# First loads of a hybrid decoder layer divided between two DMA queues

## Chip, cores and metric

The kernel runs on all 8 cores of one Trainium2 chip, each with an eighth of the sequence. The metric is the device time of the slowest core in microseconds. Before the change it is 130.37 us, the median of 3 runs (130.28 to 130.66).

## The reference

```
xn   = rms_norm(x, norm_g)
proj = xn @ w_in                       # (2048 x 1024) @ (1024 x 3328), fp32
q, k, v, g_attn, b_gate, c_gate, h_in, g_conv = split(proj)
attn = sliding_window_sink_attention(rope(q), rope(k), v, sinks)   # window 128, 8 Q heads, 2 KV heads
y_attn = attn * silu(g_attn)
y_conv = b_gate * conv3(c_gate * h_in) * silu(g_conv)
out  = rms_norm(x + concat(y_attn, y_conv) @ w_out, final_g)
```

## The kernel before

Each core has 256 rows of its own and 128 rows ahead of them (W = 384 columns of the transposed x, three tiles of 128). The model dimension of 1024 is cut into 8 slices of 128, called k. Every fp32 operand of a product is split in a high part, written by ScalarE as a rounded copy, and a low part, the remainder, written by VectorE; a product is then three matmul passes (high by high, low by high, high by low).

The work around the change is the **feed**. Before anything else, Q, K and V are accumulated over k in PSUM: `feed(k)` on TensorE takes x's slice k (`x[:, k]`, 192 KB), the K|V columns of the weights for that k (128 KB in 256 pieces of 512 bytes) and the Q columns (256 KB in 512 pieces of 512 bytes). So x comes in 128 pieces of 1536 bytes for a k. SyncE (SP) issues the three loads of a k one behind the other in the order x, K|V, Q (L339, L340, L342), for k = 0 to 7, then the full weight tiles from item 6 (G[0]) on (L335). ScalarE issues the 4 KB of `g_in` (L548) as its first instruction, then loads the table of Exp (L550).

The order of each engine is written out by hand. ScalarE runs for each k `split_feed(k)`: x_hi = x times g_in (L427), the high part of K|V (L432; for k = 0 VectorE does it, L681), the high part of Q (L434). Between them stand the squares of x for the norm, two k at a time: `square_x(i)` (L447) reads x of k = 2i and 2i + 1. `square_x(0)` stands between `split_feed(0)` and `split_feed(1)`. VectorE's `split_feed(k)` writes x_lo (L676) and the low parts (L685, L690). TensorE's `feed(k)` runs K|V matmuls (L1084, onto ps_t and ps_o) and Q matmuls (L1091, onto ps_s), each group behind the wait for its operands; ahead of feed(0) stand ten warm-up matmuls on zeros (L1249). In feed(1) the order is K|V high, Q high, K|V and Q with x_lo, K|V low, Q low.

Behind feed(6) the sums of squares are taken (L1148), and behind feed(7) come the products of the other projections, in the order of a list (`product`, L1126, from G[0]), with the attention between them, and at the end the output products (L1215). `split_feed` reuses four buffers (`RING`).

Of the kernel before, what the change touches and what calls it, by code (L numbers as in the profile page):

```python
# [24 lines left out]
P = 128  # L25
# [19 lines left out]
KT = D_MODEL // P  # L45
# [15 lines left out]
QC = 4 * P  # L61
# [29 lines left out]
ROPE_AFTER = 6  # L91
SMALL_AFTER = 8
G_FIN_AFTER = 25

WARM_UP = 10

# [5 lines left out]
def hybrid_layer(nc, x_t, x_own, g_in_t, w_items, sinks, taps_t, g_final, rope, halo_bias, out):  # L102

    with ExitStack() as ctx:
        def sb(name, shape, dt=F32):
            return ctx.enter_context(nc.sbuf_tensor(name, shape, dt))
# [4 lines left out]
        def sem(name):  # L111
            return ctx.enter_context(nc.semaphore(name))

        def flat(buf):
            return buf[:, :, :].rearrange("p k t -> p (k t)")
# [11 lines left out]
        feed_raw = flat(w_raw)[:, 0:KT * FC].rearrange("p (k c) -> p k c", k=KT)  # L127
# [30 lines left out]
        g_in = sb("g_in", [P, KT])  # L158
# [45 lines left out]
        kv_in = [sem(f"kv_in{k}") for k in range(KT)]  # L204
        q_in = [sem(f"q_in{k}") for k in range(KT)]
        w_in_sbuf = [sem(f"w_in_sbuf{i}") for i in range(RAW)]
        g_in_in = sem("g_in_in")
# [111 lines left out]
        def tile_of(item):  # L319
            return MIX_TILE["A" if item[0] == "A" else "B", item[1]]  # L320

        block = ctx.enter_context(nc.Block())

        @block.sync
        def _(sp):
            def load_w(j):
                slot = j % RAW
                if FEED <= j - RAW:
                    sp.wait_ge(w_lo, j - RAW - FEED + 1)
                elif slot < FEED:  # L330

                    k = min(KT - 1, ((slot + 1) * D_MODEL - 1) // FC)
                    sp.wait_ge(q_lo_done, k + 1)
                    sp.wait_ge(kv_lo_done, k + 1)
                sp.dma_start(w_raw[:, slot], w_items[j]).then_inc(w_in_sbuf[slot], 16)  # L335

            for k in range(KT):
                rows = slice(k * P, (k + 1) * P)
                sp.dma_start(x[:, k], x_t[:, k]).then_inc(x_in[k], 16)  # L339
                sp.dma_start(feed_raw[:, k, QC:].rearrange("p (j c) -> p j c", c=P),  # L340
                             w_items[4:6, :, rows].rearrange("j p c -> p j c")).then_inc(kv_in[k], 16)
                sp.dma_start(feed_raw[:, k, 0:QC].rearrange("p (j c) -> p j c", c=P),  # L342
                             w_items[0:4, :, rows].rearrange("j p c -> p j c")).then_inc(q_in[k], 16)
            for j in range(FEED, N):
                load_w(j)
                if j == ROPE_AFTER:
                    sp.dma_start(rope_raw, rope[0:ROT_DIM]).then_inc(rope_in, 16)
                if j == ROWS_AFTER:
                    sp.dma_start(h[:, :, :], x_own.rearrange("b p d -> p b d")).then_inc(x_own_in, 16)
                if j == SMALL_AFTER:  # L350
                    sp.dma_start(sink[:, :], sinks.partition_broadcast(P)).then_inc(consts_in, 16)
                    sp.dma_start(taps[:, :, :], taps_t).then_inc(consts_in, 16)
                    sp.dma_start(before_bias[:, :], halo_bias).then_inc(consts_in, 16)
                if j == G_FIN_AFTER:

                    sp.wait_ge(x_lo_done, KT)
                    sp.wait_ge(squared, KT // 2)
                    sp.dma_start(g_fin, g_final.partition_broadcast(P)).then_inc(g_fin_in, 16)

            for i in PARTS_OF[0]:  # L360
                b, c0, c1 = PARTS[i]
                sp.wait_ge(finished, i + 1)
                sp.dma_start(out[b, :, c0:c1], h[:, b, c0:c1]).then_inc(stored, 16)
            sp.wait_ge(finished, len(PARTS_OF[0]) + 1)
            sp.dma_start(out[1, :, BY_ACT:], h[:, 1, BY_ACT:]).then_inc(stored, 16)
            sp.wait_ge(stored, 16 * 4)
# [55 lines left out]
        def _(act):  # L422
            def split_feed(k):
                if k == 0:
                    act.wait_ge(g_in_in, 16)
                act.wait_ge(x_in[k], 16)
                act.activation(x_hi[:, k], x[:, k], ACT.Copy, scale=g_in[:, k:k + 1]).then_inc(x_hi_done, 1)  # L427
                if k >= RING:
                    act.wait_ge(fed, k - RING + 1)
                if k:  # L430
                    act.wait_ge(kv_in[k], 16)
                    act.activation(feed_split[:, k % RING, 0, QC:], feed_raw[:, k, QC:], ACT.Copy).then_inc(kv_hi_done, 1)  # L432
                act.wait_ge(q_in[k], 16)
                act.activation(feed_split[:, k % RING, 0, 0:QC], feed_raw[:, k, 0:QC], ACT.Copy).then_inc(q_hi_done, 1)  # L434
# [9 lines left out]
            def square_x(i):  # L444
                for k in (2 * i, 2 * i + 1):
                    act.wait_ge(x_in[k], 16)
                act.activation(squares[i].rearrange("p (k t) -> p k t", k=2), x[:, 2 * i:2 * i + 2], ACT.Square,  # L447
                               scale=D_MODEL ** -0.5).then_inc(squared, 1)
# [96 lines left out]
                act.activation(mix_hi[:, tile], y[:, tile], ACT.Copy).then_inc(mix_hi_done, 1)  # L545

            def start():
                act.dma_start(g_in[:, :], g_in_t).then_inc(g_in_in, 16)  # L548
                act.wait_ge(zeroed, 1)
                act.activation(ones[:, :], zeros[:, :], ACT.Exp)  # L550

# [6 lines left out]
            def finish_last_block():  # L558
# [5 lines left out]
                act.dma_start(out[1, :, 0:BY_ACT], h[:, 1, 0:BY_ACT]).then_inc(stored, 16)  # L564

            start()
            split_feed(0)
            square_x(0)
            split_feed(1)
            split_feed(2)  # L570
            split_feed(3)
            split_feed(4)
# [785 lines left out]
```

## Time and profile before

| what | value |
|---|---|
| median of the runs | 130.37 us |
| the profiled execution's own time | 130.64 us |
| its span, slowest core (core 3) | 129.1 us |
| spans of all cores | 125.7 to 129.1 us |
| TensorE busy | 118.0 us, 91% |
| VectorE, ScalarE busy | 95.1 us, 80.4 us |
| share of TensorE in the chain that ended last | 86% |
| share of DMA in that chain | 6% |

The span runs from the first to the last instruction of a core. The own time of the profiled execution is 1.5 us more than the span and 0.27 us more than the median. "Granted clock" is the share of TensorE's full clock of 2.4 GHz; 0.50 is 1.2 GHz. In the timeline, what stands in brackets is how long the engine was idle ahead of the instruction and what ended it.

### The profile page before, as it was taken

To read this page: it belongs to the slowest core of one execution; us is meant where nothing else is said; L and a number is where in the kernel's file an instruction comes from. 1 tells how busy PE (TensorE), PEld (TensorE's weight loads), DVE (VectorE), ACT (ScalarE), POOL (GpSimd) and SP (SyncE) were. 2 spreads that over 40 slices of the span, in tenths; PEclk is the share of its full clock that TensorE was granted. 3 is DMA by queue.
4 is the path that set the end of the run, shared out by engine and by line. 5 is a ranking of instruction groups with operands and counts; after the bars stand their busy time and mean duration, and the time that the engine had idled before them with its cause. 6 is when DMAs were issued, how large, how long until landed. Compare 5 with 4: busy or idle time off the path is not lost.

```text
span 129.1 us, 2754 instructions; the slowest of 8 cores (125.7 to 129.1 us)
## 1 busy us (share of the span) xinstructions
PE 118.0 (91%) x829; PEld 110.7 (86%) x829; DVE 95.1 (74%) x181; ACT 80.4 (62%) x172; POOL 19.6 (15%) x33
## 2 busy tenths in 40 slices
PE   4953999999999999999999999999999999999920
PEld 4832888898999999999999999999999988888820
DVE  1333789734399978998997998999879999950460
ACT  4165699540899529967967779999747527102440
POOL 3000000005100000204003308434430020000110
PEclk9998699999999999999999999999999999999998
DMA  3579989999999963995079554385830000000044
GB/s 77 145 157 247 320 229 208 220 287 315 323 330 339 322 253 114 348 282 204 38 190 293 174 162 168 113 197 178 183 147 3 3 0 0 0 5 0 0 162 165
DMA packets 13199, 22.27 MB, mean 172 GB/s; under 512 B 1520, under 2 KB 8816, under 8 KB 13184
## 3 DMA queue, kind: packets, MB, share of 16 engines
q1 hardware_dynamic: 12896, 21.89, 56.7%
q10 hardware_dynamic: 288, 0.20, 0.5%
q8 instruction: 7, 0.11, 0.3%
q14 instruction: 8, 0.07, 0.2%
HBM read 21.04 MB, written 1.05 MB: 171 GB/s over the span
## 4 chain that ended last, share of the span: by engine, by line
PE 86%; DMA 6%; SPq 2%; ACT 1%; issue 1%; POOLq 0%; DVE 0%; ACTq 0%; DVEq 0%
PE ps_proj L1126 45%; PE ps_s L1215 9%; PE ps_s L1091 8%; DMA w_raw<-in_w_items 6%; PE ps_t L1215 4%; PE ps_t L1084 4%; PE ps_s L1185 3%; PE ps_o L1208 3%; PE ps_r L1215 2%; PE ps_o L1215 2%; PE ps_o L1084 2%; PE ps_t L1196 1%; PE ps_r L1148 1%; PE ps_s L1173 1%; SPq L339 1%
## 5 line engine op out<-in xcount | busy, mean ns | idle before, releaser
L1126 PE MATMUL ps_proj<-x_hi,w_split 128*128 128x256 f32 (+1 forms) x320 | 59.8, 284 | 0.0
L1126 PEld LDWEIGHTS ps_proj<-x_hi,w_split 128*128 128x128 f32 x320 | 50.3, 190 | 0.2
L1126 PE MATMUL ps_proj<-x_lo,w_split 128*128 128x256 f32 (+1 forms) x160 | 45.2, 282 | 0.0
L695 DVE TENSOR_TENSOR w_split<-w_raw,w_split 128x1024 fp32r<-128x1024 f32 x28 | 33.6, 1223 | 3.4 <-ACT w_split L442 3.4
L442 ACT ACTIVATE w_split<-w_raw 128x1024 fp32r<-128x1024 f32 x28 | 29.1, 1066 | 4.4 <-PE ps_r L1215 2.0
L1126 PEld LDWEIGHTS ps_proj<-x_lo,w_split 128*128 128x128 f32 x160 | 30.4, 190 | 0.1
L1091 PE MATMUL ps_s<-w_split,x_hi 128*128 128x512 f32 x32 | 10.7, 417 | 2.9 <-ACT w_split L434 2.9
L388 POOL TENSOR_TENSOR x<-x,r_all 128x256 f32<-128x256 f32 x4 | 3.8, 953 | 37.3 <-DVE x L795 37.3
L1215 PE MATMUL ps_s<-w_split,mix_hi 128*128 128x512 f32 x32 | 9.2, 393 | 0.0
L690 DVE TENSOR_TENSOR w_split<-w_raw,w_split 128x512 fp32r<-128x512 f32 x8 | 5.5, 690 | 4.7 <-ACT w_split L434 4.6
L434 ACT ACTIVATE w_split<-w_raw 128x512 fp32r<-128x512 f32 x8 | 5.0, 629 | 5.2 <-DMA w_raw<-in_w_items 5.2
L1084 PEld LDWEIGHTS ps_t<-w_split,x_hi 128*128 128x128 f32 x32 | 6.1, 198 | 2.6 <-issue 1.3
L1091 PEld LDWEIGHTS ps_s<-w_split,x_hi 128*128 128x128 f32 x32 | 5.2, 197 | 3.4 <-issue 3.3
L1084 PE MATMUL ps_t<-w_split,x_hi 128*128 128x256 f32 x32 | 6.7, 294 | 0.9 <-ACT w_split L432 0.9
L512 ACT ACTIVATE probs<-probs,inv 128x128 f32<-128x128 f32 x16 | 5.1, 392 | 2.0 <-DVE inv L862 2.0
L504 ACT ACTIVATE probs<-probs,neg_max 128x128 f32<-128x128 f32 x16 | 6.2, 391 | 0.2 <-DVE neg_max L849 0.2
L1215 PEld LDWEIGHTS ps_s<-w_split,mix_hi 128*128 128x128 f32 x32 | 5.6, 188 | 0.9
L381 POOL TENSOR_TENSOR r<-mean_eps,minus_half 128x3 f32<-128x3 f32 x1 | 1.7, 1742 | 27.8 <-DVE mean_eps L706 27.8
L1215 PE MATMUL ps_t<-w_split,mix_hi 128*128 128x512 f32 x16 | 5.8, 392 | 0.0
L427 ACT ACTIVATE x_hi<-x,g_in 128x384 fp32r<-128x384 f32 x8 | 4.9, 608 | 1.3 <-DMA g_in<-in_g_in_t 1.0
L545 ACT ACTIVATE mix_hi<-x 128x256 fp32r<-128x256 f32 x8 | 3.2, 411 | 3.8 <-DVE x L812 3.6
L676 DVE SCALAR_TENSOR_TENSOR x_lo<-x,g_in,x_hi 128x384 fp32r<-128x384 f32 x8 | 4.9, 613 | 0.9 <-ACT x_hi L427 0.9
(143 smaller groups left out, 211.4 us busy)
## 6 DMA issues: line engine op xcount, KB each, us to landing
w_raw<-in_w_items SPq DMA_DIRECT2D x28, 512.0 KB, 6.6
w_raw<-in_w_items SPq DMA_DIRECT2D x8, 256.0 KB, 7.1
x<-in_x_t SPq DMA_DIRECT2D x8, 192.0 KB, 6.5
w_raw<-in_w_items SPq DMA_DIRECT2D x8, 128.0 KB, 6.3
h<-in_x_own SPq DMA_DIRECT2D x1, 1024.0 KB, 8.9
x<-in_g_final SPq DMA_DIRECT2D x1, 512.0 KB, 6.9
out<-h SPq DMA_DIRECT2D x2, 256.0 KB, 2.1
out<-h SPq DMA_DIRECT2D x1, 320.0 KB, 2.5
```

Of the source, the lines that this page charges most:

```text
L427: act.activation(x_hi[:, k], x[:, k], ACT.Copy, scale=g_in[:, k:k + 1]).then_inc(x_hi_done, 1)
L434: act.activation(feed_split[:, k % RING, 0, 0:QC], feed_raw[:, k, 0:QC], ACT.Copy).then_inc(q_hi_done, 1)
L442: act.activation(w_split[:, split_slot(j), 0], w_raw[:, j % RAW], ACT.Copy).then_inc(w_hi, 1)
L504: act.activation(probs[:, un % 2, i], probs[:, un % 2, i], ACT.Exp, bias=neg_max[:, un, i:i + 1], scale=SCALE, accum_out=row_sum[:, un, i: ...
L512: ins = act.activation(probs[:, un % 2, i], probs[:, un % 2, i], ACT.Copy, scale=inv[:, un, i:i + 1])
L676: dve.scalar_tensor_tensor(x_lo[:, k], x[:, k], g_in[:, k:k + 1], x_hi[:, k].bitcast(F32), ALU.mult, ALU.subtract).then_inc(x_lo_done, 1)
L690: dve.tensor_tensor(feed_split[:, k % RING, 1, 0:QC], feed_raw[:, k, 0:QC], feed_split[:, k % RING, 0, 0:QC].bitcast(F32), ALU.subtract).t ...
L695: dve.tensor_tensor(w_split[:, split_slot(j), 1], w_raw[:, j % RAW], w_split[:, split_slot(j), 0].bitcast(F32), ALU.subtract).then_inc(w_l ...
L1084: mm = pe.matmul(kv_bank[t], (x_hi, x_lo)[v][:, k, t * P:(t + 1) * P], hl[:, w, QC:], start=k == 0 and first and t != 1, stop=last and w == 1,
L1091: mm = pe.matmul(q_bank[b], (x_hi, x_lo)[v][:, k, (1 + b) * P:(2 + b) * P], hl[:, w, 0:QC], start=k == 0 and first, stop=last and w == 1)
L1126: mm = pe.matmul(bank(j), w_split[:, split_slot(j), w, k * P:(k + 1) * P], (x_hi, x_lo)[v][:, k, W - n:], start=k == 0 and i == 0, stop=k ...
L1215: return pe.matmul(ps_out[i], (mix_hi, mix_lo)[v][:, ITEMS[j][1], b * P:(b + 1) * P], w_split[:, split_slot(j), w, c0:c1], start=first, st ...
```

## The change

The K|V and Q loads of k = 0 and k = 1 are issued by ScalarE, in the order K|V(0), Q(0), K|V(1), Q(1), as its first instructions. `g_in` is issued by SP between x(0) and x(1). SP's order becomes x(0), g_in, x(1), x(2), K|V(2), Q(2), x(3) and so on. `square_x(0)` moves from ahead of `split_feed(1)` to behind it. The sizes and pieces of the loads stay, as do the semaphores that they raise.

```diff
--- before.py
+++ after.py
@@ -91,6 +91,9 @@
 ROPE_AFTER = 6
 SMALL_AFTER = 8
 G_FIN_AFTER = 25
+
+
+ACT_FEEDS = 2
 
 WARM_UP = 10
 
@@ -319,6 +322,14 @@
         def tile_of(item):
             return MIX_TILE["A" if item[0] == "A" else "B", item[1]]
 
+        def load_kv(engine, k):
+            engine.dma_start(feed_raw[:, k, QC:].rearrange("p (j c) -> p j c", c=P),
+                             w_items[4:6, :, k * P:(k + 1) * P].rearrange("j p c -> p j c")).then_inc(kv_in[k], 16)
+
+        def load_q(engine, k):
+            engine.dma_start(feed_raw[:, k, 0:QC].rearrange("p (j c) -> p j c", c=P),
+                             w_items[0:4, :, k * P:(k + 1) * P].rearrange("j p c -> p j c")).then_inc(q_in[k], 16)
+
         block = ctx.enter_context(nc.Block())
 
         @block.sync
@@ -334,13 +345,16 @@
                     sp.wait_ge(kv_lo_done, k + 1)
                 sp.dma_start(w_raw[:, slot], w_items[j]).then_inc(w_in_sbuf[slot], 16)
 
-            for k in range(KT):
-                rows = slice(k * P, (k + 1) * P)
+            def load_x(k):
                 sp.dma_start(x[:, k], x_t[:, k]).then_inc(x_in[k], 16)
-                sp.dma_start(feed_raw[:, k, QC:].rearrange("p (j c) -> p j c", c=P),
-                             w_items[4:6, :, rows].rearrange("j p c -> p j c")).then_inc(kv_in[k], 16)
-                sp.dma_start(feed_raw[:, k, 0:QC].rearrange("p (j c) -> p j c", c=P),
-                             w_items[0:4, :, rows].rearrange("j p c -> p j c")).then_inc(q_in[k], 16)
+
+            load_x(0)
+            sp.dma_start(g_in[:, :], g_in_t).then_inc(g_in_in, 16)
+            load_x(1)
+            for k in range(ACT_FEEDS, KT):
+                load_x(k)
+                load_kv(sp, k)
+                load_q(sp, k)
             for j in range(FEED, N):
                 load_w(j)
                 if j == ROPE_AFTER:
@@ -545,7 +559,9 @@
                 act.activation(mix_hi[:, tile], y[:, tile], ACT.Copy).then_inc(mix_hi_done, 1)
 
             def start():
-                act.dma_start(g_in[:, :], g_in_t).then_inc(g_in_in, 16)
+                for k in range(ACT_FEEDS):
+                    load_kv(act, k)
+                    load_q(act, k)
                 act.wait_ge(zeroed, 1)
                 act.activation(ones[:, :], zeros[:, :], ACT.Exp)
 
@@ -565,8 +581,8 @@
 
             start()
             split_feed(0)
+            split_feed(1)
             square_x(0)
-            split_feed(1)
             split_feed(2)
             split_feed(3)
             split_feed(4)
```

## Rows read from the trace of the kernel before

**Rows 1.** Spans and mean granted clock of the cores

```profile
...
core 0: 128.0 us, clock 0.994
core 1: 128.3 us, clock 0.990
...
core 3: 129.1 us, clock 0.982
core 4: 128.7 us, clock 0.983
...
core 7: 126.0 us, clock 0.992
...
```

**Rows 2.** Core 3, stretches: busy PE, PEld, DVE, ACT, POOL; clock, DMA, GB/s

```profile
...
5.00:10.00 5.00, 2.94 (x16) 2.15 (x15) 1.89 (x4) 2.29 (x4) 0.00 (x0) 1.00 0.71 165
10.00:15.00 5.00, 3.29 (x12) 2.76 (x13) 2.88 (x6) 3.01 (x7) 0.00 (x0) 0.68 1.04 278
15.00:20.00 5.00, 5.00 (x31) 4.44 (x31) 3.99 (x8) 4.29 (x9) 0.00 (x0) 0.97 0.90 248
...
```

**Rows 3.** Timeline of core 3, 4 to 16 us (start, length, engine, operation, idle before)

```profile
...
4.07 0.62 ACT L427 ACTIVATE x_hi<-x,g_in 128x384 fp32r<-128x384 f32 x1 [1.00 <-DMA g_in<-in_g_in_t]
...
6.99 0.63 ACT L434 ACTIVATE w_split<-w_raw 128x512 fp32r<-128x512 f32 x1 [2.31 <-DMA w_raw<-in_w_items]
7.69 0.85 ACT L447 ACTIVATE attn<-x 128x768 f32<-128x768 f32 x1
...
8.44 0.60 ACT L427 ACTIVATE x_hi<-x,g_in 128x384 fp32r<-128x384 f32 x1
...
9.69 0.42 ACT L432 ACTIVATE w_split<-w_raw 128x256 fp32r<-128x256 f32 x1 [0.64 <-DMA w_raw<-in_w_items]
...
10.25 0.47 PE L1084 MATMUL ps_t<-w_split,x_hi 128*128 128x256 f32 x2 [0.85 <-ACT w_split L432]
...
12.06 0.61 ACT L427 ACTIVATE x_hi<-x,g_in 128x384 fp32r<-128x384 f32 x1
...
13.17 0.63 ACT L434 ACTIVATE w_split<-w_raw 128x512 fp32r<-128x512 f32 x1 [0.19 <-DMA w_raw<-in_w_items]
...
15.62 0.63 ACT L434 ACTIVATE w_split<-w_raw 128x512 fp32r<-128x512 f32 x1 [0.41 <-DMA w_raw<-in_w_items]
...
```

**Rows 4.** Chain that ended last, core 3 (start, length, what)

```profile
...
3.48 7.96 DMA w_raw<-in_w_items
...
11.53 0.64 ACT w_split L434
...
12.30 1.19 PE ps_s L1091 x2
...
28.37 1.23 PE ps_r L1148 x12
...
```

**Rows 5.** Timeline of core 3, 1 to 4 us: issues and the table load

```profile
...
1.06 0.41 ACTq L548 DMA_DIRECT2D g_in<-in_g_in_t  x1
...
1.49 0.42 SPq L340 DMA_DIRECT2D w_raw<-in_w_items  x1
1.56 1.28 ACT L550 ACT_TABLE_LOAD   x1 [1.56 <-DVE zeros L892]
...
3.48 0.47 SPq L342 DMA_DIRECT2D w_raw<-in_w_items  x1
...
```

**Rows 6.** DMA queues of core 3 from 2.7 to 3.0 us

```profile
...
q1 hardware_dynamic: 62, 0.08, 75.4%
q10 hardware_dynamic: 91, 0.00, 17.0%
...
```

**Rows 7.** Busy time in stretches, core 3, between the halves of the clock

```profile
...
12.30:15.26 2.96, 2.96 (x10) 2.58 (x11) 2.67 (x5) 2.35 (x5) 0.00 (x0) 0.50 1.06 309
...
```

**Rows 8.** Chain that ended last, core 1

```profile
...
17.05 11.50 DMA w_raw<-in_w_items
...
```

**Rows 9.** Busy time in stretches, core 7

```profile
...
5.00:10.00 5.00, 4.56 (x20) 3.62 (x19) 2.10 (x5) 2.82 (x5) 0.00 (x0) 1.00 0.92 237
...
```

## The prediction

> **What bounds the kernel now.** I read the spans of the cores first: the time is that of the slowest, core 3 at 129.1 us, with cores 4, 1 and 0 within 1.1 us of it and core 7 three microseconds faster [rows 1]. The matmuls are the same on all, so what differs must lie where the cores wait. The stretches of core 3 show where: TensorE is busy 2.94 of 5 us from 5 to 10 us, 3.29 of 5 from 10 to 15, and then without a gap [rows 2]. The timeline of those ten microseconds names what it lacks. ScalarE waits 2.31 us for Q(0), which lands at 6.9; K|V(1) lands at 9.6 (0.64 us of waiting); from there TensorE has only the first K|V matmuls of feed(1), at 10.25, until Q(1) lands [rows 3]. The chain says the same: Q(1) is issued at 3.48, lands at 11.44, is copied by 12.17, TensorE goes on at 12.30, and from then to the sums of squares at 28.37 and the end it never waits again [rows 4]. So the end of core 3 is the landing of Q(1) plus a constant. One thing adds to the constant: after the poor stretch the clock is granted at 0.50 from 12.30 to 15.26 [rows 7], 1.2 instead of 2.4 GHz, which costs up to half of 2.96 us, 1.5 us.
>
> Core 1 has another bound. Its chain goes through a weight tile issued at 17.05 that lands at 28.55 [rows 8], behind all of the feed: 4.6 MB of feed and 0.5 MB of G[0] have to pass first. The change moves no bytes away, so core 1 stays at about 128.3 unless the transfers as a whole become faster.
>
> **The change, part by part.**
>
> *Issue.* An issue takes 0.42 to 0.47 us on its queue [rows 5]. Q(1) is now sixth on SP, at 3.48. As ScalarE's fourth it would be issued after about 1.06 + 3 x 0.48 = 2.5 us, 1.0 us earlier. x(1) and x(2) also move forward on SP, since K|V and Q no longer stand between them; x(2) comes up at about 2.5 instead of 4.0.
>
> *ScalarE's start.* One issue of 0.41 becomes four of about 0.46 with gaps, so the table load of 1.28 starts some 1.5 us later, at 3.1 instead of 1.56 [rows 5]; with the small activation behind it x_hi(0) can start at 4.6 instead of 4.07 [rows 3]. g_in, now second on SP, would be there by then. The first K|V matmuls come 0.5 us later. Behind them TensorE waits for the copy of Q(0) anyway, which ends at 7.62 [rows 3], so this costs 0; if Q(0) came at 5 it would cost the 0.5.
>
> *The square.* It takes 0.85 us ahead of x_hi(1) [rows 3]. Without it x_hi(1) ends at about 8.3 instead of 9.04, but K|V(1) lands only at 9.6, so on core 3 this gives 0; where K|V(1) is early it gives up to 0.75. It now stands ahead of x_hi(2), which went at 12.06 straight behind the copy of Q(1) [rows 3]. Add 0.85: the copies of feed(2) for K|V and Q are ready some 2.6 and 3.25 us after Q(1) has landed. TensorE starts on Q(1) 0.86 us after the landing (12.30 less 11.44). From there to the sums are 16.1 us, or 14.6 at full clock, for five feeds and all of feed(1) but its first K|V matmuls: 2.5 a feed, 2.1 for that rest. So it asks for K|V(2) at 2.95 and for Q(2) at 3.3. That is just covered, and it costs 0 to 0.1. On VectorE x_lo(2) and the low parts move along and have a further matmul group as cover.
>
> *The landing of Q(1).* This is the term that decides, and nothing of before shows two full queues side by side, so I bound it. Ahead of Q(1) in SP's queue were x(0), K|V(0), Q(0), x(1), K|V(1): with itself 1152 KB, landed at 11.44. Its own queue now holds 768 KB with it. But SP's queue works at the same time, and its x(1), x(2), K|V(2) and Q(2) are issued early enough to compete. The one case of two queues in the trace is g_in beside x(0): in 0.3 us 91 packets of ScalarE's queue started and 62 of SP's [rows 6], mixed, although x(0) was issued at the same moment and had started first. So the engines serve both. With equal bytes from each queue, 1536 KB pass before Q(1) is complete. The landings of before tell when that is: 1152 KB at 11.44, 1728 KB (Q(2)) at 13.1, 2304 KB (Q(3)) at 15.5 [rows 3, 4]. Between the first two, 1536 KB gives 12.5: Q(1) lands 1.1 us later than now. The lower bound is a gain of 1.0 us by the issue (or more, if the transfers speed up, below); the upper one, packet for packet, is worked out below. I take equal bytes, between these, because the larger packets of x help SP, but ScalarE's queue has its first loads under way before x(1) is issued.
>
> The Trainium skill, page "DMA: Bandwidth & Descriptors", section "Issuing engines are not separate DMA queues", holds that loads issued by several engines run on the same 16 DMA engines and that only issue time is saved; the interleaved g_in agrees, and by the saving alone the sum would be a gain of 1.0 us.
>
> *The clock.* TensorE then starts at 13.4. If the half clock still ended at 15.26, 1.9 us would pass at half speed instead of 2.96, and 0.5 of the 1.1 came back. If it lasts as long as now, nothing does. I take 0.1 back for core 3; core 0, with no such stretch now and 1.1 us in hand, could also fall into one.
>
> **The sum.** Issue and landing +1.1, square +0 to +0.1, start 0, clock -0.1: +1.0 to +1.1 on the slowest core. On the profiled execution's own 130.64 that is 131.7; the median of the runs stands 0.27 lower, so 131.4 us. Differences below about 0.3% (0.4 us) can't be told from none.
>
> **The rivals.**
>
> *Packet for packet* (slower). x comes in 128 packets a load, K|V in 256, Q in 512. ScalarE's four loads are 1536 packets; as many of SP's reach through x(3) into K|V(3), 1.2 MB. Together that is 1990 KB, which landed at about 14.2. Q(1) would be 2.8 us later, less 0.5 to 1 of the clock's loss: +2.3, 132.7 us. For it: g_in's packets kept pace with x's, which are 48 times as large [rows 6]. Against: the head start. The Trainium skill, same page, section "Queues, rings and completion order", says that each DMA engine goes round the queues packet by packet; the g_in packets agree, and no row here shows it for full queues.
>
> *Two queues draw more* (faster; the rival on the other side). From 5 to 10 us the engines moved only 165 GB/s at a busy share of 0.71, though nine loads had been issued; from 10 to 15 they moved 278 [rows 2]. Core 7 moved far more in the first of these stretches [rows 9] and ended 3.1 us earlier. If each queue keeps only so many reads in flight, a second one fills the idle 0.29. At 278 GB/s from 5 us on, 1536 KB would be through before 10 us, Q(1) would land at about 9.5 and TensorE start 2 us earlier, perhaps with no fall of the clock; the G[0] tile of core 1 comes earlier as well. The slowest core would gain 1.0 to 2.5 us; I put 1.5: 128.9 us. It decides from the point where the rate before Q(1) rises by a third (1536 over 1152): below that, Q(1) is later than now. Against: a packet that waits on memory may hold its DMA engine for both queues.
>
> *A transfer hidden anyway* (same). The rate rises by about that third, or the total sets the time as on core 1: Q(1) and G[0] land where they do now, 130.4 us. That the earlier issue does nothing because SP already ran far ahead of the transfers ends here too.
>
> **How the numbers follow.** Equal bytes 0.33; packet for packet 0.14; more drawn 0.34; no difference 0.19. A part of the equal-bytes case, with the clock in its favour, falls in the band of no difference, and a part of the last falls on either side. So faster 0.35, same 0.20, slower 0.45. The signs are near balance: the likeliest case alone ranges from 130.8 to 132.2. The range that holds 8 in 10 runs from 128.9, the middle of the gain, to 132.9, packet for packet.
>
> **What would show it.** Right: on the slow cores the issue of Q(1) at about 2.5, its landing at 12 to 13, x(2) and K|V(2) landed before it, the wait ahead of the Q(1) matmuls longer, the sums of squares at about 29.4 instead of 28.37. Wrong: Q(1) landed before 11, a DMA share near 1 from 5 to 10 us and fewer than 2 us of idle TensorE from 6 to 12. If Q(1) is early and the end is not, the bound has gone to feed(2)'s copies behind the square, or to the G[0] tile.

## The result, and the profile after

The kernel with the change takes 131.87 us, the median of 6 runs (131.58 to 133.14), against 130.24 us (6 runs, 128.82 to 130.66): a ratio of 1.0186, 95% interval 1.0107 to 1.0265. The ratio compares the means of the runs in the faster of the two states in which such a program runs (132.30 us for five of the six with the change, 129.89 for all six before), so it is larger than the 1.0125 of the medians. The change makes the kernel slower; whether by less or more than 2% the interval leaves open. The profiled execution took 133.14 us with a span of 131.6 us, 2.5 us more than that of before [rows 1]. Repeated later (e0 below) the ratio was 1.0116 (1.0023 to 1.0209).

The spans of the cores after the change; the slowest is again core 3:

```profile
...
core 0: 126.3 us, clock 0.987
core 1: 128.2 us, clock 0.996
...
core 3: 131.6 us, clock 0.961
core 4: 128.6 us, clock 0.994
...
core 7: 127.4 us, clock 0.976
...
```

The chain of core 3 now begins on ScalarE's queue (start, length, what):

```profile
...
1.05 0.47 ACTq L326
...
1.55 0.48 ACTq L330
...
2.06 0.53 ACTq L326
...
2.62 10.30 DMA w_raw<-in_w_items
...
13.00 0.64 ACT w_split L448
...
13.78 1.19 PE ps_s L1107 x2
...
30.86 1.23 PE ps_r L1164 x12
...
```

Set this beside [rows 4]. Q(1) is issued 0.86 us earlier (2.62 against 3.48) and lands 1.48 us later (12.92 against 11.44): it is under way for 10.3 us instead of 7.96. Its first matmul is at 13.78 instead of 12.30, and the sums of squares at 30.86 instead of 28.37, 2.49 later. That is the whole of the 2.5 us between the spans. Of these, 1.48 are the landing; the other 1.0 lie between the first Q(1) matmul and the sums, where both kernels run the same matmuls and TensorE does not wait. The stretches show it (busy PE, PEld, DVE, ACT, POOL; clock, DMA share, GB/s):

```profile
...
13.78:19.03 5.25, 5.25 (x17) 4.57 (x18) 4.70 (x10) 5.25 (x12) 0.00 (x0) 0.50 0.87 205
...
```

Here TensorE works for 5.25 us at a granted clock of 0.50, where before it was 2.96 [rows 7]. What that costs is read from the matmuls: a pass of five (two for Q, three for K|V) takes 1.49 us in the stretch, from 15.41 to 16.90 in the timeline below, and 0.82 us behind it (19.50 to 20.32 in the same trace). So 45% of the stretch is lost, 2.4 us instead of 1.3, and the difference is the 1.0 us that was missing. In the repeat e0 the slowest core, core 0, has such a stretch too, 6.83 us long:

```profile
...
12.24:19.07 6.83, 5.96 (x20) 5.21 (x21) 5.43 (x11) 6.56 (x13) 0.00 (x0) 0.50 0.96 268
...
```

One thing has to be known to read this column. The clock records of a core begin when it is first granted the full clock, and ahead of them the column shows 1.00 all the same. Core 0 of the kernel before:

```profile
...
5.84 0.77 PE L1084 MATMUL ps_t<-w_split,x_hi 128*128 128x256 f32 x2 [0.52 <-DVE w_split L681]
...
8.39 1.19 PE L1091 MATMUL ps_s<-w_split,x_hi 128*128 128x512 f32 x2 [0.29 <-ACT w_split L434]
...
```

The second line has the same 1.19 us as core 3 has at 0.50 [rows 4], and the first is longer than the 0.47 us of core 3 at the full clock [rows 3]. By the same sign six of the eight cores before started the feed at the half clock and were granted the full one between 6.2 and 10.4 us. Cores 3 and 4 had it from 5.0 us on, lost it at 11.8, core 3 in its wait for Q(1) and core 4 just behind it, and had it back at 15.2. After the change three cores lose it in the feed, and in e0 six.

The timeline of core 3 shows the start of the feed:

```profile
...
3.20 1.28 ACT L566 ACT_TABLE_LOAD   x1 [3.20 <-issue]
...
4.68 0.62 ACT L441 ACTIVATE x_hi<-x,g_in 128x384 fp32r<-128x384 f32 x1
...
5.55 0.48 PE L1100 MATMUL ps_t<-w_split,x_hi 128*128 128x256 f32 x2 [0.24 <-ACT x_hi L441]
...
7.38 0.63 ACT L448 ACTIVATE w_split<-w_raw 128x512 fp32r<-128x512 f32 x1 [2.08 <-DMA w_raw<-in_w_items]
...
9.30 0.62 ACT L441 ACTIVATE x_hi<-x,g_in 128x384 fp32r<-128x384 f32 x1 [1.29 <-DMA x<-in_x_t]
...
10.79 0.42 ACT L446 ACTIVATE w_split<-w_raw 128x256 fp32r<-128x256 f32 x1 [0.87 <-DMA w_raw<-in_w_items]
...
11.35 0.47 PE L1100 MATMUL ps_t<-w_split,x_hi 128*128 128x256 f32 x2 [1.57 <-ACT w_split L446]
...
13.00 0.63 ACT L448 ACTIVATE w_split<-w_raw 128x512 fp32r<-128x512 f32 x1 [1.80 <-DMA w_raw<-in_w_items]
...
13.54 0.83 ACT L461 ACTIVATE attn<-x 128x768 f32<-128x768 f32 x1
...
15.41 1.05 PE L1107 MATMUL ps_s<-w_split,x_lo 128*128 128x512 f32 x2
...
16.90 1.05 PE L1107 MATMUL ps_s<-w_split,x_hi 128*128 128x512 f32 x2
...
```

The table load starts 1.64 us later than in [rows 5], x_hi(0) 0.61 later and the first matmul of the feed 0.47 later than its 5.08. Q(0) still ends the next wait, now at 7.3. K|V(1) lands at 10.7 instead of 9.6, and the copy of Q(1) at 13.00 has waited 1.80 us. The square of the first two k now follows it. By the landing events of the same trace x(2) was there at 10.5, 2.4 us ahead of Q(1); before, it landed at 12.0, 0.5 behind it. These two have changed places. K|V(2), at 13.3, is still behind Q(1) on core 3; it is ahead of it on two of the eight cores.

Two queues side by side (from 5 to 10 us; packets, MB, share of the 16 DMA engines' time):

```profile
...
q10 hardware_dynamic: 827, 0.41, 41.7%
q1 hardware_dynamic: 475, 0.47, 39.5%
...
```

0.41 MB came on ScalarE's queue, 0.47 MB on SP's. All of the latter had been behind Q(1) before, apart from x(1). Five other cores show much the same; on cores 0 and 6, whose transfers were faster, SP's queue moved 0.83 and 0.85 MB and ScalarE's 0.40 and 0.45. Up to the landing of Q(1) the account is different. Core 3 until 12.92 us, with the change:

```profile
...
q1 hardware_dynamic: 1894, 1.36, 44.1%
q10 hardware_dynamic: 1600, 0.79, 29.1%
...
```

and until 11.44 us, before:

```profile
...
q1 hardware_dynamic: 2470, 1.60, 59.5%
...
```

By its landing 2.15 MB had passed instead of 1.60: 0.55 MB more on core 3, and 0.41 MB more in the mean over the cores. From 5 to 10 us the two queues together moved hardly more than the one:

```profile
...
5.00:10.00 5.00, 3.25 (x16) 2.19 (x15) 1.59 (x3) 1.54 (x3) 0.00 (x0) 1.00 0.81 175
10.00:15.00 5.00, 1.81 (x7) 1.48 (x8) 1.76 (x4) 2.41 (x5) 0.00 (x0) 0.72 1.02 276
...
```

175 and 276 GB/s, against 165 and 278 in [rows 2]. In the mean over the eight cores the first of these is 195 against 190 before.

### The profile page after: what moved, and what is told of

The parts are those of the page before. It is cut to its first block, busy times and chain, and to the rows that moved or that the text cites. A ratio compares the mean times of both kernels' runs of the same rounds, so it can differ in the third digit from the quotient of the medians.

```text
span 131.6 us, 2754 instructions; the slowest of 8 cores (126.3 to 131.6 us)
## 1 busy us (share of the span) xinstructions
PE 119.3 (91%) x829; PEld 111.5 (85%) x829; DVE 95.0 (72%) x181; ACT 79.8 (61%) x172; POOL 19.5 (15%) x33
## 4 chain that ended last, share of the span: by engine, by line
PE 85%; DMA 8%; ACT 1%; ACTq 1%; issue 1%; POOLq 0%; DVE 0%; DVEq 0%
PE ps_proj L1142 44%; PE ps_s L1107 9%; PE ps_s L1231 8%; DMA w_raw<-in_w_items 8%; PE ps_t L1231 4%; PE ps_t L1100 4%; PE ps_s L1201 3%; PE ps_o L1224 3%; PE ps_r L1231 2%; PE ps_o L1231 2%; PE ps_o L1100 2%; PE ps_t L1212 1%; PE ps_r L1164 1%; ACTq L326 1%; PE ps_s L1189 1%
## 5 line engine op out<-in xcount | busy, mean ns | idle before, releaser
L1107 PE MATMUL ps_s<-w_split,x_hi 128*128 128x512 f32 x32 | 11.4, 442 | 3.1 <-ACT w_split L448 3.1
```

The lines of the kernel that those rows point to most:

```text
L1107: mm = pe.matmul(q_bank[b], (x_hi, x_lo)[v][:, k, (1 + b) * P:(2 + b) * P], hl[:, w, 0:QC], start=k == 0 and first, stop=last and w == 1)
```

## The experiments

The landing of Q(1) is read from each profiled trace as the last of the 16 increments of its semaphore, on all eight cores; the ratios are to the kernel before, timed on the same chip, with their 95% intervals.

| kernel | ratio | Q(1) lands, mean / latest core |
|---|---|---|
| before | 1 | 10.4 / 11.4 us |
| the change | 1.0186 (1.0107 to 1.0265) | 11.5 / 12.9 |
| e0, the change again | 1.0116 (1.0023 to 1.0209) | 12.2 / 12.9 |
| e1, queues only | 1.0131 (1.0067 to 1.0194) | 11.7 / 12.9 |
| e2, square only | 1.0019 (0.9966 to 1.0072) | 10.4 / 11.9 |
| e3, one k on ScalarE | 0.9985 (0.9936 to 1.0035) | 10.1 / 10.9 |
| e4, SP holds x(2) back | 1.0266 (1.0168 to 1.0365) | 8.7 / 9.5 |
| e5, four k on ScalarE | 1.0297 (1.0231 to 1.0363) | 12.0 / 13.0 |
| e6, k = 0, 1 spread over both | 1.0170 (1.0074 to 1.0265) | 10.0 / 12.2 |
| e7, before with matmuls on zeros | 1.0059 (1.0017 to 1.0101) | 9.8 / 11.3 |
| e8, the change with them | 1.0126 (1.0059 to 1.0192) | 10.9 / 11.8 |
| e9, one queue, x(2) ahead of Q(1) | 1.0150 (1.0010 to 1.0291) | 11.3 / 12.4 |
| e10, K\|V alone on ScalarE | 1.0030 (0.9962 to 1.0099) | 10.5 / 12.5 |

One profiled execution differs from the next. The three kernels whose loads are those of before (before, e2, e7) have means of 9.8 to 10.4 us, the four with the loads of the change (the change, e0, e1, e8) 10.9 to 12.2: the two groups are apart, but a difference of half a microsecond between two rows means nothing.

The kernel before itself ranged from 128.3 to 133.2 us over the runs beside them, so single runs tell little here and the intervals are wide.

**e0, the change again.**

> The change itself once more, as the yardstick for the other kernels of this call. Sharing theory: ratio 1.010 to 1.026 as measured first; Q(1) lands 1 us or more later than in the kernel before.

Measured 1.0116; Q(1) lands later than 11.4 us on seven of the eight cores. It holds.

**e1, the queues alone.** The change with the square back in its place:

```diff
             split_feed(0)
+            square_x(0)
             split_feed(1)
-            square_x(0)
```

> The loads on two queues as in the change, the first square back ahead of split_feed(1). Sharing theory: nearly the whole loss is here, ratio 1.010 to 1.026, Q(1) lands at 12 to 13 us on the slow cores. Square theory (the square ahead of x_hi(2) makes TensorE late for feed(2)): ratio within 0.3% of 1.

Measured 1.0131, Q(1) at up to 12.9 us. The loss is here.

**e2, the square alone.** The kernel before with

```diff
             split_feed(0)
-            square_x(0)
             split_feed(1)
+            square_x(0)
```

> All loads as before, only the first square moved behind split_feed(1). Sharing theory: ratio 0.997 to 1.003, as K|V(1) lands behind the square. Square theory: ratio 1.010 or more.

Measured 1.0019, with 1 inside the interval: the square costs nothing that can be seen, within 0.7%. The two add up to the change within their intervals.

**e3, one k on ScalarE.**

```diff
-ACT_FEEDS = 2
+ACT_FEEDS = 1
...
-            load_x(1)
             for k in range(ACT_FEEDS, KT):
```

> ScalarE issues only K|V(0) and Q(0); SP issues x(0), g_in, x(1), K|V(1), Q(1) and so on; square as in the change. Sharing theory: SP's own loads ahead of Q(1) and ScalarE's together are the same 1152 KB as before, so Q(1) is no later: ratio 0.993 to 1.002, with Q(0) later than before. Rival (anything on ScalarE's queue delays the start, by the table load 1.5 us later): ratio 1.005 or more.

Measured 0.9985. ScalarE still issues two loads ahead of its table load, and x_hi(0) starts at 5.06 on its slowest core, later than in the kernel before, but nothing of k = 2 can overtake Q(1), which lands at 10.9 at the latest. Q(0), expected to be later, landed earlier (6.2 against 6.8 us in the mean). So the second queue as such and ScalarE's later start cost nothing that can be seen; the interval leaves room for a loss of 0.35%. The chain of its slowest core has Q(1) under way for 8.01 us, as before:

```profile
...
2.91 8.01 DMA w_raw<-in_w_items
...
```

**e4, SP holds x(2) back.** The change with

```diff
             for k in range(ACT_FEEDS, KT):
+                if k == 2:
+                    sp.wait_ge(kv_in[1], 16)
                 load_x(k)
```

> The change, but SP waits until K|V(1) has landed before it issues x(2) and all that follows. Sharing theory: without x(2), K|V(2) and Q(2) beside it, Q(1) lands at or before the 11.4 us of the kernel before (9.5 to 11 on the slow cores), the half clock is shorter, and most of the loss is gone: ratio 0.990 to 1.005, unless the pause of SP makes feed(2) late. Rival (ScalarE's queue is itself slow for these pieces of 512 bytes): Q(1) still lands after 12 and the ratio stays above 1.008.

The first half held, more clearly than expected: without SP's later loads beside it, Q(1) lands at 8.2 to 9.5 us on every core, 1.7 us earlier than in the kernel before in the mean. The second half was wrong: the ratio is 1.0266, the pause costs more than it gives. Q(2) is late now. Rows of core 1, the wait and then the stretches (columns as above):

```profile
...
14.98 0.63 ACT L450 ACTIVATE w_split<-w_raw 128x512 fp32r<-128x512 f32 x1 [3.18 <-DMA w_raw<-in_w_items]
...
15.75 0.89 PE L1109 MATMUL ps_s<-w_split,x_hi 128*128 128x512 f32 x2 [3.22 <-ACT w_split L450]
...
```

```profile
...
5.00:10.00 5.00, 3.74 (x21) 3.05 (x21) 3.43 (x7) 3.40 (x6) 0.00 (x0) 1.00 0.67 177
10.00:15.00 5.00, 2.48 (x15) 1.74 (x13) 1.16 (x3) 1.20 (x4) 0.00 (x0) 1.00 0.70 165
15.00:20.00 5.00, 4.25 (x16) 3.76 (x17) 3.28 (x7) 3.80 (x8) 0.00 (x0) 0.66 1.03 288
...
```

TensorE waits 3.2 us for Q(2), issued at 8.87. The transfers begin slowly a second time: 165 GB/s from 10 to 15 us, 172 in the mean over the cores, where the kernel before moves 278 on core 3 [rows 2] and 299 in the mean. The slow stretch from 5 to 10 us of all these kernels thus is not tied to k = 0 and 1; after a pause it came back.

**e5, four k on ScalarE.**

```diff
-ACT_FEEDS = 2
+ACT_FEEDS = 4
...
             load_x(1)
+            load_x(2)
+            load_x(3)
```

> K|V and Q of the first four k on ScalarE's queue, x(0), g_in, x(1), x(2), x(3) and the rest on SP's. Sharing theory: Q(1) as late as with two k or later by 0 to 0.5 us (x(2), x(3) then K|V(4) beside it), and Q(2) and Q(3) overtaken as well, since x(4), K|V(4), Q(4) and later pass beside them: ratio 1.012 to 1.035. Rival (the second queue adds throughput after a slow start): with twice the load on it the ratio falls below that of the change, under 1.008.

The ratio, 1.0297, is the one that sharing gave, but the kernel tests something else as well, which I had not foreseen. Its queue fills and holds ScalarE itself. Core 0's timeline:

```profile
...
5.27 2.14 ACTq L326 DMA_DIRECT2D w_raw<-in_w_items  x1
...
7.43 1.18 ACTq L330 DMA_DIRECT2D w_raw<-in_w_items  x1
...
8.71 1.28 ACT L568 ACT_TABLE_LOAD   x1 [8.71 <-issue]
...
10.11 0.60 ACT L443 ACTIVATE x_hi<-x,g_in 128x384 fp32r<-128x384 f32 x1
...
10.96 0.77 PE L1102 MATMUL ps_t<-w_split,x_hi 128*128 128x256 f32 x2 [5.65 <-ACT x_hi L443]
...
```

The issues take up to 2.14 us, the table load starts at 8.71 and TensorE's first matmul of the feed at 10.96. It shows no throughput gained by more load on the second queue (191 GB/s from 5 to 10 us in the mean over the cores, 190 before); it is no measure of the sharing.

**e7 and e8, the clock.** Matmuls on zeros, as in the warm-up, stand in TensorE's waits; e7 is the kernel before with them, e8 the change:

```diff
+            def keep_busy(n):
+                for _ in range(n):
+                    pe.matmul(ps_proj[0][:, 0:W], k_st[:, 0, 0:P], k_st[:, 0], start=True, stop=True)
...
+                if k == 1:
+                    keep_busy(3)
                 pe.wait_ge(x_hi_done, k + 1)
...
                     kv(1, 0)
+                    keep_busy(4)
                     pe.wait_ge(q_hi_done, 1)
...
+                    if k == 1:
+                        keep_busy(6)
                     pe.wait_ge(q_hi_done, k + 1)
```

> The kernel before with 13 matmuls on zeros in TensorE's waits: 4 ahead of Q(0), 3 ahead of K|V(1), 6 ahead of Q(1). Clock theory: the stretch of half clock in the feed is shorter or gone on the slow cores, up to 1.5 us back there, ratio 0.988 to 0.998; if the clock does not follow, 1.000 to 1.008 from matmuls that run over the landing.

> The change with the same 13 matmuls on zeros. Clock theory: the landing of Q(1) stays late but the half clock behind it goes; against the kernel before 1.000 to 1.012, against its own partner with the matmuls in it the difference is the landing alone, 1.0 to 1.5 us. If the clock does not follow, 1.012 to 1.025.

In both profiled executions no core lost the full clock in the feed once it had been granted it. Only from 123 us on, when the last products are done, do all fall to 0.50, as in every kernel here. Of e8:

```profile
...
core 0: 129.1 us, clock 0.992
...
core 3: 129.2 us, clock 0.989
...
core 7: 127.9 us, clock 0.987
...
```

The lowest mean is 0.987, where the change has 0.961 on core 3 above (3.3 us of that core's half clock are at the end, where TensorE is idle). The clock was not full all along, though: the records of cores 0 and 3 of e8, its slowest, begin only at 11.1 and 10.4 us, and their first feed matmuls have the half clock's length. Yet e7 is not faster than the kernel before: its ratio is 1.0059, and the medians of all runs are equal (130.14 and 130.09). That the matmuls cost what the clock gave back is my reading, no run separates them. e8 against the kernel before is 1.0126; divided by e7 it is 1.0067, about 0.9 us (the medians, 130.80 and 130.14, differ by 0.66). So with no loss of the clock in the waits, the late landing costs some 0.7 to 0.9 us, less than the 1.0 to 1.5 expected; the rest of the loss fits the clock, but the intervals overlap, so its size is not settled by these runs.

**e6, both k spread over both queues.** The change with

```diff
             load_x(0)
-            sp.dma_start(g_in[:, :], g_in_t).then_inc(g_in_in, 16)
-            load_x(1)
+            load_q(sp, 0)
+            load_q(sp, 1)
...
-                for k in range(ACT_FEEDS):
-                    load_kv(act, k)
-                    load_q(act, k)
+                load_kv(act, 0)
+                act.dma_start(g_in[:, :], g_in_t).then_inc(g_in_in, 16)
+                act.dma_start(x[:, 1], x_t[:, 1]).then_inc(x_in[1], 16)
+                load_kv(act, 1)
```

> Both queues again, but nothing of k = 2 beside k = 0 and 1: SP issues x(0), Q(0), Q(1), then x(2) and so on; ScalarE issues K|V(0), g_in, x(1), K|V(1). 1152 KB pass until Q(1) is complete, as before, though it is issued third on SP, at about 2.0 instead of 3.5. Sharing theory: Q(1) lands at 10 to 11.4 on the slow cores and the loss is gone: ratio 0.990 to 1.003. Rival (two queues are slower in themselves, or ScalarE's later start costs): ratio 1.008 or more.

The expected time was wrong: 1.0170 is what the rival gave. The profiled execution is the slowest of its six, 132.64 us. The chain of its slowest core, core 4, shows another load in the place of Q(1):

```profile
...
2.57 9.41 DMA w_raw<-in_w_items
...
12.62 0.77 PE ps_t L1101 x2
...
```

The DMA is K|V(1), ScalarE's fourth, issued at 2.57 and landed at 11.98; Q(1) is early in the mean (10.0), but now it is K|V(1) that is overtaken: it lands at 11.2 in the mean, 2.1 later than before, behind Q(1) on seven of the eight cores and behind x(2) on six. On core 4 it is just ahead of both (12.16 and 12.52). So nothing here needs the rival, and e3 and e10, which load a second queue without a loss, speak against it. It also speaks against my rule of equal bytes. ScalarE's four loads are 452 KB, so K|V(1) should have been there after some 900 KB, at about 9.6 by the landings of before. From 5 to 10 us on core 4:

```profile
...
q1 hardware_dynamic: 973, 0.60, 45.3%
q10 hardware_dynamic: 409, 0.32, 35.4%
...
```

0.60 MB against 0.32, 973 packets against 409: neither bytes nor packets are equal.

**e9, the same order on one queue.** All on SP's queue, as before, with this order at the front:

```diff
+            for load, k in ((load_x, 0), (load_kv, 0), (load_q, 0), (load_x, 1), (load_kv, 1),
+                            (load_x, 2), (load_kv, 2), (load_q, 1), (load_q, 2)):
+                load(k)
+            for k in range(3, KT):
+                load_x(k)
+                load_kv(k)
+                load_q(k)
```

> The kernel before, all on SP's queue, with x(2) and K|V(2), 320 KB, issued ahead of Q(1): the order in which the change lets them land. Sharing theory: bytes ahead of Q(1) are what counts, not the queue; Q(1) lands 0.5 to 1.5 us later than before, ratio 1.004 to 1.015. Rival (the second queue itself is at fault): ratio within 0.3% of 1.

Measured 1.0150 (1.0010 to 1.0291), Q(1) 0.9 us later in the mean and 1.0 on the latest core. Without any second queue, 320 KB ahead of Q(1) do what the change does. Q(1) is also issued 1.0 us later here (4.5 us), but K|V(2), the load ahead of it, lands only at 9.0 us or later, so the queue never ran out of work and the later issue does not explain the later landing. The interval is wide and its lower end still touches the rival's 0.3%; it is the landing of Q(1), later on one queue as on two, that speaks against the rival.

**e10, only K|V on ScalarE.** The change with g_in and K|V(0), K|V(1) on ScalarE's queue and x and Q on SP's:

```diff
-            load_x(0)
-            sp.dma_start(g_in[:, :], g_in_t).then_inc(g_in_in, 16)
-            load_x(1)
-            for k in range(ACT_FEEDS, KT):
+            for k in range(KT):
                 load_x(k)
-                load_kv(sp, k)
+                if k >= ACT_FEEDS:
+                    load_kv(sp, k)
                 load_q(sp, k)
...
+                act.dma_start(g_in[:, :], g_in_t).then_inc(g_in_in, 16)
                 for k in range(ACT_FEEDS):
                     load_kv(act, k)
-                    load_q(act, k)
```

> ScalarE issues g_in, K|V(0) and K|V(1), 260 KB in all; SP issues x(0), Q(0), x(1), Q(1), then x(2), K|V(2), Q(2) and so on; square as in the change. Nothing of k = 2 can pass beside Q(1) except for the little that ScalarE's queue no longer takes, and K|V(1) cannot be held up behind x(1). Sharing theory: Q(1) and K|V(1) both land by 9 to 11.4 us, ratio 0.990 to 1.001. Rival (any feed load on the second queue costs): ratio 1.008 or more.

Measured 1.0030, with 1 inside the interval. Q(1) lands as before in the mean, by 12.5 on one core. No loss that can be told, and no gain either, although Q(1) is issued at 2.5.

## Why it came out as predicted, and where it did not

*The landing of Q(1)* was put at 12.5, 1.1 us later. On core 3 it was 12.92, 1.48 later; in the mean over the cores 1.2 later in the first profile and 1.9 in the second, and the latest core 1.5 in both. The mechanism is shown from several sides: queues alone (e1) give it, one k (e3) does not, holding SP back (e4) turns it into a gain of 1.7 us at the landing, and the same order on one queue (e9) gives it again. The size of the term was 0.4 us short on the slowest core. One sign did not come: K|V(2) was to land ahead of Q(1) as well, and did so on two cores only.

*Equal bytes* came near the landing by an account that does not hold as it stands. It took 1152 KB (1.18 MB) as what had passed at 11.44 us before; the trace has 1.60 MB there, as loads behind Q(1) were already coming in. As a difference it fits: 0.39 MB more were forecast, 0.41 more passed in the mean over the cores and 0.55 on core 3, while packet for packet asked for 0.86 more and a landing at 14.2. As a share it does not: from 5 to 10 us bytes were nearly equal on six cores, on the other two SP's queue moved twice as much, up to the landing on core 3 it moved 1.36 MB against 0.79, and e6 fits neither bytes nor packets. That the time of the landing came out so near is partly luck, and the step is no rule.

The Trainium skill, page "DMA: Bandwidth & Descriptors", section "Queues, rings and completion order", has each DMA engine go round the queues by packets; the rows of the change from 5 to 10 us (827 and 475 packets) and those of e6 (409 and 973) do not bear out an equal count of the packets that the profile lists. Whether its packets are the same as those of the profile no run here shows.

*The clock* is the step that failed. I took 0.1 us back; on core 3 TensorE worked for 5.25 instead of 2.96 us at the half clock, which cost 1.0 us more. The sums of squares came at 30.86, not at about 29.4. The remark that one more core might fall into such a stretch was nearer, but its ground was misread: core 0 before had no record of a half clock because it ran at half until 10.4 us.

*The size.* A loss of 1.0 us was forecast. The medians give 1.6, the ratio of 1.0186 gives 2.4, and the repeat's 1.0116 gives 1.5. For the profiled execution 131.7 was forecast and 133.14 measured: of the 1.4 that are missing, 0.4 are the landing and 1.1 the clock, slightly more than is missing. That 131.4 is nevertheless within 0.5 us of the median of 131.87 is in part luck, since the profiled execution, whose chain the sum followed, was the slowest of its six and the clock term had the wrong sign there. The upper end of the range, 132.9, is packet for packet reckoned from the profiled execution's 130.64; its own line, from the median, has 132.7.

*Issue, start, square.* Q(1) was issued at 2.62 (forecast 2.5), x_hi(0) started at 4.68 (4.6), the first matmul 0.47 later (0.5), all hidden behind Q(0) as said. The square was put at 0 to 0.1; e2 cannot tell it from 0, with an interval of 0.7 us either way.

*More drawn by two queues* fell: 175 GB/s from 5 to 10 us on core 3 (195 in the mean, 190 before), against the 220 (a third above 165) from which it would decide. *Hidden anyway* fell with the landing itself.

## What to carry to other kernels

Here a second queue did not bring its load forward. Its loads shared the DMA engines with what the first queue could now issue behind them. So write down what may pass beside the load that the first consumer waits for, and put nothing there that is needed later. The issue time saved (0.86 us here) was not on the path, since the transfer took 8 us and more. Where the start of a kernel decides, look at the last core, and at what a longer wait does to TensorE's clock afterwards.

## Not expected

- After a pause of SP's queue the transfers began slowly again: 172 GB/s from 10 to 15 us in the mean over the cores of e4, against 299 before. What sets this slow beginning is open.
- Four K|V and Q pairs filled ScalarE's queue so that an issue took up to 2.14 us and stopped ScalarE's own work until 8.7 us (e5).
- A queue's share follows neither bytes nor packets in general: ScalarE's to SP's from 5 to 10 us is 0.41 to 0.47 MB on core 3 of the change, 0.40 to 0.83 on its core 0, and 0.32 to 0.60 on core 4 of e6.
- The profile's clock column shows 1.00 until a core's first clock record, also where the matmuls have the length of the half clock (core 0 before, up to 10.4 us).
